# Second mixer: gates, two output branches and output projection as 2x2 block products of seven instead of eight

### What is the reference?

```python
def mixer_out(y, xh, p_rest, ...):
    z, uv, gate_a, gate_b = split_cols(p_rest, [SSD_WIDTH, 2 * MLP_WIDTH, D_MODEL, D_MODEL])
    ssd = ssd_output(y, xh, z, d_skip, ssd_norm_w)
    u, v = jnp.split(jax.nn.gelu(uv), 2, axis=-1)
    sgu = spatial_gating(u, v, n_chunks, ln_w, ln_b, w_s, b_s)
    merged = jax.nn.sigmoid(gate_a) * (ssd @ w_pa) + jax.nn.sigmoid(gate_b) * (sgu @ w_pb)
    return merged @ w_o
...
p_l = xm_l @ w_in_l
h = h + g1_l * mixer_out(...)
```

### What does the change do?

Each of the five products is cut into 2x2 blocks (features by tokens, and both halves of the 1024 inputs) and made with seven block products instead of eight, the scheme that the first block's feed-forward uses already. There are 20 units: for each quarter of the output columns gate_a, gate_b, w_pa, w_pb, and then four of w_o. A unit loads 1024x256 weights into one of the two slots. VectorE forms sums of weight blocks (`weight_sums`) and of the activations (`right_sums`), and puts the block products together (`collect`) after ScalarE has copied the first one. The unit's 28 products of 128x128 by 256 tokens go into four banks.

```diff
+        HT = T // 2
+        wsum = [arena[:, wsum_at + 1536 * i:wsum_at + 1536 * (i + 1)].rearrange("p (s k c) -> p s k c", s=3, c=128)
+                for i in range(2)]
+        blocks = [arena[:, scan_at + 1280 * i:scan_at + 1280 * (i + 1)].rearrange("p (b t) -> p b t", t=HT)
+                  for i in range(4)]
+        assert wsum_at + 3072 <= scan_at and scan_at + 5120 <= mem["size"]
+
+        def four_sums(flat):
+
+            return flat.rearrange("p (c k h t) -> p c k h t", c=2, k=4, h=2)
+
+        xm_sum = four_sums(state[0].rearrange("p a b -> p (a b)"))
+        y_sum = four_sums(arena[:, b_tok_at:b_tok_at + 4096])
+        sgu_sum = four_sums(tail)
+        merged_sum = four_sums(xbc_flat[:, 0:4096])
+        T1, B11, T3, B21, B22, T2, T4 = range(7)
...
+        KINDS = (("w_in_2", GA), ("w_in_2", GB), ("w_pa_2", 0), ("w_pb_2", 0))
+
+        def w_blocks(side):
+
+            return ring[side].rearrange("p (d k f c) -> p d k f c", d=2, k=4, f=2)
...
-            with sp.Fori(1, 9) as i:
-                slot_free(i + (MERGE - 1), 0)
-                load(0, 128, [of("w_in_2", GA - 128, i, 128, 128), of("w_in_2", GB - 128, i, 128, 128)])
-                slot_free(i + (MERGE - 1), 1)
-                load(1, 128, [of("w_pa_2", -128, i, 128, 128), of("w_pb_2", -128, i, 128, 128)])
+            def joint_load(u, name, c0):
+                sp.wait_ge(unit_done, JOINT + u + 1)
+                to = w_blocks(u % 2).rearrange("p d k f c -> p d k (f c)")
+                for half in range(2):
+                    sp.dma_start(to[:, half, :, :], tiles(d[name][0, 512 * half:512 * half + 512, c0:c0 + 256]))\
+                      .then_inc(w_ready[u % 2], 16)
+
+            for u in range(16):
+                name, c0 = KINDS[u % 4]
+                joint_load(u, name, c0 + u // 4 * 256)
             sp.wait_ge(s["mix_used"], 8)
             sp.wait_ge(s["res_out"], 16)
             sp.dma_start(res, d["res_scratch"]).then_inc(s["res_back"], 16)
-            single(WO, 4, 0, "w_o_2")
+            for u in range(16, 20):
+                joint_load(u, "w_o_2", (u - 16) * 256)
...
-            with pe.Fori(0, 4) as i:
-                for turn in range(2):
-                    for side in range(2):
-
-                        pe.wait_ge(w_ready[side], (i * 2 + turn + MERGE) * 32 + 32)
-                        pe.wait_ge(bank_free[side], i * 2 + turn + MERGE)
-                        if side == 0 and turn:
-                            pe.wait_ge(s["mix_used"], 8)
-                            pe.wait_ge(s["gstd"], 4)
-                        if side:
-                            pe.wait_ge(s["y_ok"], 8)
-                            pe.wait_ge(s["mix_used"], 8)
-                        for half in range(2):
-                            x = (y, sgu)[half] if side else xm
-                            for k in range(KT):
-                                c = (half * KT + k) * 128
-                                mm = pe.matmul(bank(4 * turn + side + 2 * half), ring[side][:, c:c + 128],
-                                               x[:, k, :], start=(k == 0), stop=(k == KT - 1))
-                        mm.then_inc(unit_done, 1)
-            pe.wait_ge(bank_free[1], WO + 1)
-            units(WO, 4, merged, T)
+
+            def joint_unit(u, x, x_sum):
+
+                m = u % 2
+                wv, sv, b0 = w_blocks(m), wsum[m], 4 * m
+                for k in range(4):
+                    if u == 16:
+                        pe.wait_ge(s["merged_sums"], k + 1)
+                    right = {B11: x[:, k, 0:HT], B21: x[:, k + 4, 0:HT], B22: x[:, k + 4, HT:],
+                             T1: x_sum[:, 0, k, 0, :], T3: x_sum[:, 0, k, 1, :],
+                             T2: x_sum[:, 1, k, 0, :], T4: x_sum[:, 1, k, 1, :]}
+                    for b, c, w, xb in ((0, 0, wv[:, 0, k, 0, :], B11), (0, HT, wv[:, 1, k, 0, :], B21),
+                                        (3, 0, sv[:, 2, k, :], B22), (1, 0, sv[:, 1, k, :], T2),
+                                        (1, HT, wv[:, 1, k, 1, :], T4), (2, 0, sv[:, 0, k, :], T1),
+                                        (2, HT, wv[:, 0, k, 1, :], T3)):
+                        mm = pe.matmul(psum[:, b0 + b, c:c + HT], w, right[xb], start=(k == 0 and c == 0),
+                                       stop=(k == 3), skip_group_check=True)
+                mm.then_inc(unit_done, 1)
+
+            for u in range(20):
+                pe.wait_ge(s["sums_ok"], u + 1)
+                if u == 0:
+                    pe.wait_ge(s["xm_sums"], 4)
+                elif u == 1:
+                    pe.wait_ge(s["mix_used"], 8)
+                    pe.wait_ge(s["gstd"], 4)
+                else:
+                    pe.wait_ge(s["collected0" if u % 2 == 0 else "collected1"], u // 2)
+                if u == 2:
+                    pe.wait_ge(s["y_sums"], 4)
+                if u == 3:
+                    pe.wait_ge(s["sgu_sums"], 4)
+                if u >= 16:
+                    joint_unit(u, merged, merged_sum)
+                else:
+                    joint_unit(u, *((xm, xm_sum), (xm, xm_sum), (y, y_sum), (sgu, sgu_sum))[u % 4])
...
-            with act.Fori(0, 4) as i:
-                for turn in range(2):
-                    act.wait_ge(unit_done, (i * 2 + turn + MERGE) * 2 + 3)
-
-                    act.wait_ge(bank_free[1], i * 2 + turn + MERGE)
-                    act.activation(gates[turn][0], bank(4 * turn), ACT.Sigmoid)
-                    act.activation(gates[turn][1], bank(4 * turn + 2), ACT.Sigmoid).then_inc(bank_free[0], 1)
+            for u in range(20):
+                act.wait_ge(unit_done, JOINT + u + 3)
+                act.copy(blocks[u % 4][:, 4, :], psum[:, 4 * (u % 2), 0:HT]).then_inc(s["first_ok"], 1)
+                if u < 16 and u % 4 < 2:
+                    act.wait_ge(s["collected0" if u % 2 == 0 else "collected1"], u // 2 + 1)
+                    act.activation(blocks[u % 4][:, 0:4, :], blocks[u % 4][:, 0:4, :], ACT.Sigmoid)\
+                       .then_inc(s["sig_ok"], 1)
...
+            def right_sums(x, x_sum, k, ready):
+
+                lo, hi = x[:, k, :].rearrange("p (h t) -> p h t", h=2), x[:, k + 4, :]
+                dve.tensor_tensor(x_sum[:, 0, k, :, :], x[:, k:k + 5:4, HT:], lo, ALU.subtract)
+                dve.drain()
+                dve.tensor_tensor(x_sum[:, 1, k, 0, :], hi[:, HT:], x_sum[:, 0, k, 0, :], ALU.subtract)
+                dve.drain()
+                dve.tensor_tensor(x_sum[:, 1, k, 1, :], hi[:, 0:HT], x_sum[:, 1, k, 0, :], ALU.subtract)\
+                   .then_inc(s[ready], 1)
+
+            def weight_sums(u):
+
+                side = u % 2
+                dve.wait_ge(w_ready[side], (MERGE + u // 2) * 32 + 32)
+                if u >= 2:
+                    dve.wait_ge(unit_done, JOINT + u + 1)
+                wv, sv = w_blocks(side), wsum[side]
+                a11, a12, a21, a22 = wv[:, 0, :, 0, :], wv[:, 1, :, 0, :], wv[:, 0, :, 1, :], wv[:, 1, :, 1, :]
+                dve.tensor_tensor(sv[:, 0, :, :], a21, a22, ALU.add)
+                dve.tensor_tensor(a21, a11, a21, ALU.subtract)
+                dve.drain()
+                dve.tensor_tensor(sv[:, 1, :, :], sv[:, 0, :, :], a11, ALU.subtract)
+                dve.drain()
+                dve.tensor_tensor(sv[:, 2, :, :], a12, sv[:, 1, :, :], ALU.subtract).then_inc(s["sums_ok"], 1)
+
+            def collect(u):
+
+                m, out = u % 2, blocks[u % 4]
+                ps = psum[:, 4 * m:4 * m + 4, :].rearrange("p b (h t) -> p (b h) t", h=2)
+                dve.wait_ge(s["first_ok"], u + 1)
+                dve.tensor_tensor(out[:, 0:5:4, :], out[:, 4:5, :].to_broadcast([128, 2, HT]), ps[:, 1:3, :],
+                                  ALU.add)
+                dve.drain()
+                dve.tensor_tensor(out[:, 1:4:2, :], out[:, 4:5, :].to_broadcast([128, 2, HT]), ps[:, 4:6, :],
+                                  ALU.add)
+                dve.drain()
+                dve.tensor_tensor(out[:, 1, :], out[:, 1, :], ps[:, 6, :], ALU.add)
+                dve.tensor_tensor(out[:, 2:4, :], out[:, 3:4, :].to_broadcast([128, 2, HT]), ps[:, 3:5, :],
+                                  ALU.add).then_inc(s["collected0" if m == 0 else "collected1"], 1)
+
             gate_y(0)
             gate_y(1)
             dve.wait_ge(s["v_std"], 1)
@@ -1954,29 +2039,46 @@
                 gate_u(2 * (n - 4) + 1)
                 if n >= 5:
                     norm_y(n - 5)
+                right_sums(xm, xm_sum, n - 4, "xm_sums")
+            weight_sums(0)
+            weight_sums(1)
             norm_y(3)
             dve.drain()
-            with dve.Fori(0, 4) as i:
-                for turn in range(2):
-                    ga, gb = gates[turn]
-
-                    dve.wait_ge(bank_free[0], i * 2 + turn + (MERGE + 2))
-                    dve.wait_ge(unit_done, (i * 2 + turn + MERGE) * 2 + 4)
```

(56 more changed lines are left out.)

### What did one profiled run look like?

How to read it: one execution, slowest core, us unless ns; L and a number is a source line. 1 busy time by engine, 2 the same in 40 slices (tenths; PEclk the granted TensorE clock), 3 DMA queues, 4 the chain that set the end, 5 groups by cost and what they waited for, 6 DMA issues and landing times. The chain is left out here.

```text
span 3610.6 us, 38410 instructions
## 1 busy us (share of the span) xinstructions
PE 3367.5 (93%) x14592; PEld 2308.6 (64%) x14592; DVE 1615.0 (45%) x2304; ACT 662.6 (18%) x1059; POOL 310.8 (9%) x240
## 2 busy tenths in 40 slices
PE   6999987899998999987899997998969998899998
PEld 5888844588887888844488885745744443434342
DVE  4665365466646665356366635343335001311112
ACT  1111015111102111015111103323542000100001
POOL 2110000111100111000111101001220000000000
PEclk8999998999999999998999998899989999899999
DMA  5443221343323433221244321222112233799995
GB/s 131 116 114 93 76 57 30 82 116 90 102 94 82 107 97 99 78 59 35 82 103 101 105 88 30 83 71 63 42 47 76 70 99 123 305 409 410 410 409 238
DMA packets 490115, 453.19 MB, mean 126 GB/s; under 512 B 33995, under 2 KB 438782, under 8 KB 489757
## 3 DMA queue, kind: packets, MB, share of 16 engines
q1 hardware_dynamic: 487920, 449.97, 39.2%
q10 hardware_dynamic: 1452, 1.67, 0.4%
q0 software_dynamic: 640, 0.15, 0.0%
HBM read 445.96 MB, written 5.77 MB: 125 GB/s over the span
## 5 line engine op out<-in xcount | busy, mean ns | idle before, releaser
L457 PE MATMUL psum<-arena 128*128 128x256 f32 x7392 | 1622.2, 381 | 20.3 <-DVE arena L806 20.3
L457 PEld LDWEIGHTS psum<-arena 128*128 128x128 f32 x7392 | 1403.5, 190 | 221.5 <-issue 23.1
L871 DVE TENSOR_TENSOR arena<-arena 128x512 f32<-128x512 f32 (+2 forms) x152 | 96.8, 637 | 607.7 <-PE psum L457 577.9
L2149 PE MATMUL psum<-arena 128*64 128x512 f32 x1536 | 344.2, 598 | 0.8 <-ACT arena L2258 0.8
L354 POOL TENSOR_TENSOR arena<-arena 128x1024 f32<-128x1024 f32 x96 | 180.7, 1904 | 1044.4 <-DVE arena L861 999.3
L695 ACT COPY arena<-psum 128x256 f32<-128x256 f32 x104 | 38.9, 374 | 1182.1 <-PE psum L457 1182.1
L2149 PEld LDWEIGHTS psum<-arena 128*64 128x64 f32 x1536 | 106.8, 136 | 230.9 <-issue 229.9
L1386 PE MATMUL psum<-arena 128*128 128x512 f32 (+1 forms) x576 | 216.8, 537 | 12.6 <-ACT arena L1602 6.5
L1578 PE MATMUL psum<-arena 128*128 128x512 f32 x512 | 220.3, 591 | 0.0
L567 PE MATMUL psum<-arena 128*128 128x512 f32 x416 | 187.4, 608 | 9.8 <-DVE arena L1013 6.2
L2365 DVE SCALAR_TENSOR_TENSOR arena<-psum,arena 128x512 f32<-128x512 f32 x64 | 48.1, 751 | 330.3 <-PE psum L2159 330.0
(11 more groups left out here) (394 smaller groups left out, 2907.1 us busy)
## 6 DMA issues: line engine op xcount, KB each, us to landing
arena<-in_w_gate_dram SPq DMA_DIRECT2D x64, 1024.0 KB, 14.3
arena<-in_w_up_dram SPq DMA_DIRECT2D x64, 1024.0 KB, 14.8
arena<-in_w_down_dram SPq DMA_DIRECT2D x64, 1024.0 KB, 17.2
arena<-in_ffn_w_gate_dram SPq DMA_DIRECT2D x88, 512.0 KB, 5.6
arena<-in_ffn_w_up_dram SPq DMA_DIRECT2D x88, 512.0 KB, 7.1
arena<-in_ffn_w_down_dram SPq DMA_DIRECT2D x96, 384.0 KB, 3.8
arena<-in_w_in_dram SPq DMA_DIRECT2D x144, 256.0 KB, 3.1
arena<-in_ada_w_dram SPq DMA_DIRECT2D x48, 512.0 KB, 4.0
```

Of the source, the lines that this page charges most:

```text
L457: mm = pe.matmul(psum[:, b0 + b, c:c + HT], w, right(x), start=(first and c == 0), stop=last, skip_group_check=True)
L871: dve.tensor_tensor(sv[:, 0, :, :], a21, a22, ALU.add)
L2149: mm = pe.matmul(psum[64 * e:64 * e + 64, bank0 + half, :], x[:, k, 64 * e:64 * e + 64], ring[u % SLOTS][:, e, half * 512:(half + 1) * 512 ...
```

### How fast was the old version?

| what | value |
|---|---|
| time, median of 3 runs | 3611.2 us (3610.89 to 3615.24) |
| the profiled execution's own time | 3612.3 us |
| its span, mean granted clock | 3610.6 us, 0.963 |
| busy, whole span | PE 3367.5 us (93%), DVE 1615.0, ACT 662.6, POOL 310.8 |
| 2764 to 2984 us (gates and branches) | PE busy 220.00 us, DVE 23.89, ACT 14.50, granted clock 1.00, DMA share 0.29 |
| 2984 to 3016 us (projection begins) | PE busy 29.44 of 32 us, DVE 4.23, granted clock 0.95 |
| first product records after the wait at 2987 us | about 0.85 us apart for the first four, then 0.43 |
| halves of a 1 MB weight load, 2755 to 3020 us, issue to landing | 4.3 us (w_pa), 5.4 us (w_pb) |
| matmul records of 128x256 in the first block | 7392, together 1622.2 us |
| last projection record ends, last scaling on VectorE | 3044.0 us, 3044.30 to 3045.05 us |

### Faster or slower?

The kernel needs nearly the same time, 0.29% less.

| | before | after |
|---|---|---|
| time, median | 3611.13 us | 3600.37 us |
| ratio (95% interval) | | 0.9971 (0.996 to 0.9982) |
| span of the profiled execution | 3610.6 us | 3601.0 us |
| records of the last stage, PE busy | 640, 220.3 + 56.9 us | 1120, 247.5 us |
| PE waits within the stage | 2.6 us | 9.6 + 8.6 us |

One of the seven executions of the changed kernel took 9014.37 us, at a granted clock of 1.00 and with no trace that shows why; the ratio and its interval leave it out.

What follows compares the result with a forecast made beforehand. The prediction took TensorE to bound the kernel where the change acts. Its terms, -37.7 + 11 + 9.5 + 4 + 4, gave -9 us, so 3602 us, range 3594 to 3611.

Steps and rivals of the forecast that it cites:

- The products: In the last stage: 20 units of 28 products take 242 us instead of 279.7 us, 37.7 us less.
- The first wait: Before the stage's first unit: TensorE waits for VectorE's reciprocal, scaling and sums, starting 11 us later.
- The second wait: Before the output projection's third step: weight landing through merged sums take 15.5 us, 6 hidden, so 9.5 us more.
- The end: After the last unit: a copy, a collection and two scalings, 5 us for 0.9, counted as 4 us more.
- The restarts: After the two waits: TensorE restarts below full clock, 2 us each, counted as 4 us more.
- The strongest way to slower: At the units' loads: 1 MB landing 4.5 us later makes sums 1 us late in some 17 units, about 3619 us.

Runs made afterwards that it cites:

- both orders changed: Changed kernel with VectorE's third norm behind xm's and unit 0's sums, and unit 17's weight sums behind unit 15's merge: 3586.5 us.
- the first order changed alone: Changed kernel with only the last sums of xm and the weight sums of unit 0 moved ahead of the third norm of y: 3596.4 us.

### Why was the prediction right?

The forecast was 3602 us, with 3594 to 3611 and faster as the likeliest; measured were 3600.37 us, ratio 0.9971 (0.996 to 0.9982), 10.8 us less against a forecast of 9. The main cause is that TensorE, which is busy without a break in the last stage, has seven block products to make instead of eight; more than half of what that saves goes into two waits for VectorE. TensorE's busy time in the stage fell by 29.7 us, from 277.2 to 247.5 us, and the waits inside the stage rose by 15.6 us, from 2.6 to 18.2 us. With one idle product added back to every step the busy time was 282.0 us and the kernel took 3634.22 us, more than the 3610.13 us of the kernel before in the same series.

**The products.** The forecast took 12.1 us for a unit of 28 products from the first block, where the same unit already runs, so 242 us for 20. Measured were 12.12 us a unit, 242.4 us for 20. A pitch taken from the same code elsewhere in the same trace was good to 0.2%.

**The first wait**, ahead of the stage's first unit. Forecast 11 us, measured 9.6 us. The mechanism was right: VectorE had a norm of y (4.8 us), the last sums of xm (1.6 us) and the weight sums of unit 0 (2.75 us) in its queue. The size was off since the forecast let the sums of xm of the earlier rounds put this queue back by some 1.3 us, and they fell into idle time: the norm began 0.2 us after TensorE's last product ahead of the stage had ended (2763.81 against 2763.64), and 0.3 us after it in the kernel before (2764.60 against 2764.27). With the last sums of xm and the sums of unit 0 moved ahead of the norm, which nothing needs until unit 2, the wait was 4.85 us and the median 3596.4 us.

**The second wait**, ahead of the third step of the output projection, whose operand has just been made. The forecast put landing of the next unit's weights (5.9 us), their sums, collecting, product, merge and sums in a row behind unit 15, the last one ahead of the projection, 15.5 us less the 6 us that TensorE's two ready steps hide: 9.5 us. Measured were 8.6 us; the landing took 5.0 us instead of 5.9. The forecast's 5.9 us came from 5.4 us for a half load of the kernel before, in runs of 128 columns; the new loads have runs of 256 columns and landed in 4.0 to 4.3 us a half. Whether the longer runs are the reason is not shown, as no run changed them alone. With unit 15 collected and merged first and the weight sums behind it, the wait was 1.37 us and the median 3592.17 us.

**The end.** Forecast 4 us more between the last product and the experts, measured 3.5 us (a wait of 6.5 instead of 3.0 us): copy, collection and two scalings where one scaling stood. This was not tested by a run.

**The restarts.** Forecast 2 us each, two of them. Behind the waits of 9.6 and 8.6 us the granted clock was 0.50 for about 4.4 and 5.1 us, and the busy time is 5.1 us above the 20 units' 242.4 us: the two restarts cost 5.1 us instead of 4. The forecast had its 2 us from the slow records behind the kernel before's wait of 2.56 us. Behind the wait of 1.37 us the clock stayed at 1.00, which is why the new order at the projection's start gave 7.2 us of wait and 2.5 us of faster records besides.

**The strongest way to slower**, weights landing 4.5 us later than now so that every unit waits for its sums, did not come about: half loads landed in 4.0 to 4.3 us, against 4.3 to 5.4 us before, and no unit but the first and the seventeenth waited.

The terms as measured: 29.7 us less work of TensorE (restarts included), 9.6 + 8.6 - 2.6 = 15.6 us more waits inside, 3.5 us more behind: 10.6 us less, against 10.8 us by the medians. No term of the forecast erred by more than 1.4 us, and in part the errors cancelled: the units came out 0.4 and the restarts 1.1 us dearer, the waits 1.4 and 0.9 us and the end 0.5 us cheaper. The forecast gave a gain of over 0.2% the best chance; 0.29% was measured, and the interval, which ends at 0.18%, does not quite clear that mark.

Most of the two waits was the order of work on one engine and not a need of the data: the two orders took 12.0 of their 18.2 us away. What is left, 4.85 and 1.37 us, no run here tried to shorten. With both orders changed the kernel took 3586.5 us, 0.9932 (0.9917 to 0.9948) of the kernel before: the change's own gain of 10.8 us more than doubled, to 23.6 us.

### What carries over to other kernels?

A scheme that trades TensorE's products for VectorE's sums paid in steady state here, where a unit of 12.1 us left room for the landing of the next weights (5.0 us), their sums (2.75 us) and collecting (2.5 us); no run made them longer than a unit. Its losses sat at the stage's edges: the first unit, the switch to an operand that is itself just being made, and the end. Look there at what VectorE has in its queue ahead of the sums that TensorE waits for, and do not let a wait for a load that is needed one unit later stand in front of work that is needed now.

### What did the runs show of the hardware?

- A wait of 1.37 us left the granted clock at 1.00 and the records behind it at full pace, in both kernels that had it; after waits of 8.6 and 9.6 us it was 0.50 in the first 4 us, and after one of 4.85 us it was 0.58 with the first order changed alone and 0.50 with both orders changed. The wait of 2.56 us in the kernel before was followed by slow records too (window, its length, TensorE busy and records, weight loads busy and records, granted clock, DMA share, GB/s):

```profile
2987.00:2991.00 4.00, 3.89 (x6) 1.71 (x7) 0.57 0.21 62
```

- How long the half pace lasted did not follow from the wait: behind the same wait of 4.85 us it was 2.8 us with the first order changed alone and 5.8 us with both, so 1.4 or 2.9 us lost. Nor did half pace come only with long waits: among the experts, in the kernel before, the clock fell to 0.50 some 2.5 us after TensorE had come back from a wait of 1.97 us, with smaller products running. So no length of wait that is safe can be read from these runs.
- A VectorE operation on 512 float32 elements per partition took 0.69 us and one on 256 took 0.42 to 0.43 us: half the elements cost 62% of the time, so the sums of the activations, two thirds of whose operations are the small kind, cost 1.6 us a step. The Trainium skill, "VectorE: DVE Perf Modes", section "The TRN2 errata", gives (N+151)/0.96 ns for a float32 `tensor_tensor` addition of N elements, with 691 ns measured at 512. The trace agrees, with 0.69 us, for the additions and subtractions here; the estimate by that formula for 256 elements, 424 ns, agrees too.
- Half loads of 512 KB in runs of 256 columns landed in 4.0 to 4.3 us (medians by weight matrix), those in runs of 128 columns before in 4.3 to 5.4 us.
